# A decoder layer on eight cores: prompt attention with queries on partitions, put between projections and conv, and sample attention put between the gates

## What was changed

The work up to the output part is put in one list, which all engines follow. Groups come in the order 2, 1, 0. Attention is cut into 24 units (two blocks of 128 queries, four heads); the queries are on partitions. A unit has three steps on PE: scores S (a mask of 0 and -1e30 is added by a matmul with the identity, then q by k), transposes PT of the exponentials, and products PV with values to which a column of ones is attached. VectorE takes row maxima out of PSUM, ScalarE takes eight exponentials with the negated maximum as bias, VectorE copies the transposes out. Group 2's units run between group 1's projections, group 1's between group 0's, group 0's between the conv blocks. The first two groups write their results to DRAM, in float32 with maximum and denominator; they are read back and merged (VectorE and GpSimd) in the conv. The sample attention moves from the conv to the gates; a batch is four sequences together, keys and values arrive in 32 pieces with four buffers. The q, k and v weights are loaded in 9 pieces with five buffers. The host lays out inputs accordingly. The output part is the same.

Cut to its core (comments name the function):

```diff
-        PORD = (2, 1, 0)
+GORD = (2, 1, 0)
+        def u_info(u):                      # a unit: two query blocks (r, j), all four heads
+            v = u % 8
+            g = GORD[u // 8]
+            if g == 2:
+                return g, [(2 * v, 0), (2 * v + 1, 0)]
+            if g == 1:
+                return g, [(2 * (v % 2), v // 2), (2 * (v % 2) + 1, v // 2)]
+            return g, [(0, 2 * v), (0, 2 * v + 1)]
...
+        COST = {"qk": 3.5, "v": 0.9, "kp": 3.5, "vp": 0.9, "c": 5.2, "c0": 0.3, "ct": 0.2}
+        L = []
+        for bi in range(NB):
+            L += [("qk", 2, bi, 0), ("qk", 2, bi, 1)]
+        L += [("v", 2, idx) for idx in range(9)]
+        L += [("kp", 2, 0)] + [("vp", 2, r) for r in range(4)]
+        L += [("v", 2, idx) for idx in range(9, 17)]
+        for b in range(1, 4):
+            L += [("kp", 2, b)] + [("vp", 2, 4 * b + r) for r in range(4)]
+        for g in (1, 0):
+            groups = []
+            for u in range(8 * (1 - g), 8 * (1 - g) + 8):
+                groups += [[("S", u)], [("PT", u - 1)] if u else [], [("PV", u - 1)] if u else []]
+            fill = [("kp", g, 0)]
...
+            fill += [("qk", g, bi, 1) for bi in range(NB)] + [("qk", g, bi, 0) for bi in range(NB)]
...
+            fill += [("v", g, idx) for idx in range(17)]
+            L += spread(groups, fill, lambda x: COST[x[0]])
...
+        L += [("PT", 15), ("PV", 15)]
+        groups = []
+        for u in range(16, 24):
+            v = u - 16
+            groups += [[("S", u), ("RB", v)], [("PT", u - 1)] if v else [], ([("PV", u - 1)] if v else []) + ([("MG", v - 1)] if v >= 1 else []), [("YT", v - 2)] if v >= 2 else []]
+        groups += [[("PT", 23)], [("PV", 23), ("MG", 7), ("YT", 6)]]
+        fill = []
+        for i in range(4):
+            fill += [("c0", i)] + ([("ct", i - 1)] if i > 0 else []) + [("c", i, bi) for bi in range(NB)]
+        L += spread(groups, fill, lambda x: COST[x[0]])
+        L += [("ct", 3)]
+        sam = []
+        for bt in range(4):
+            sam += [[("sk", bt, q)] for q in range(3)] + [[("sk", bt, 3), ("se", bt)]]
+            sam += [[("stp", bt), ("sv", bt, 0)], [("sv", bt, 1)], [("sv", bt, 2)], [("sv", bt, 3), ("so", bt)]]
+        gates = [("g", f, bi) for f in range(8) for bi in range(5)]
+        for n, x in enumerate(gates):
+            L.append(x)
...
+            while at < len(sam) and at < (n + 1) * len(sam) / 38.0:
+                L += sam[at]
...
+        L += [("gf", 0), ("gf", 1)]
...
+            for h in range(4):              # pe_scores(u)
+                key = ("S", u, 0, h)
+                bank_free(key)
+                pe.matmul(ps[B.bank(key)], identb, masks[:, far:far + 512], start=True, stop=False, skip_group_check=True)
+            for blk, (r, j) in enumerate(blocks):
+                qsl, ksl = _sl(128 * d * j + r, 128, d), _sl(128 * d * j + r, 256, d)
+                for hf in range(2):
+                    for h in range(4):
+                        key = ("S", u, blk, h)
+                        m = pe.matmul(ps[B.bank(key)][:, 256 * blk:256 * blk + 256], qT[g][32 * h:32 * h + 32, hf, qsl], kT[g][32 * h:32 * h + 32, hf, ksl],
+                                      start=False, stop=(hf == 1), skip_group_check=True, tile_position=(32 * h, 0))
...
+            for blk in range(2):            # pe_pt(u)
+                key = ("PT", u, blk)
+                pe.wait_ge(S["ex"], 8 * u + 7 + blk)
+                bank_free(key)
+                pbf = ps[B.bank(key)].bitcast(BF16)
+                for h in range(4):
+                    for c in range(2):
+                        a = 2 * h + c
+                        m = pe.transpose(pbf[:, a * 128:(a + 1) * 128], P[:, blk, h, 128 * c:128 * c + 128], identb)
...
+                pe.wait_ge(S["ptd"], 2 * u + blk + 1)   # pe_pv(u)
...
+                for h in range(4):
+                    for c in range(2):
+                        m = pe.matmul(ps[B.bank(key)][:, 65 * h:65 * h + 65], PTt[:, blk, 2 * h + c, :], Vx[g][:, (j + c) * d + r, h, 0:65],
+                                      start=(c == 0), stop=(c == 1), skip_group_check=True)
...
+            for h in range(4):              # act_exp(u)
+                act.wait_ge(S["st"], 4 * u + 2 * (h // 2) + 2)
+                bank = ps[B.bank(("S", u, 0, h))]
+                for blk in range(2):
+                    act.activation(P[:, blk, h, :], bank[:, 256 * blk:256 * blk + 256], AF.Exp, bias=o_tile(u)[:, blk, 260 + h:261 + h], scale=SCALE).then_inc(S["ex"], 1)
...
+                if b1 == b0 + 1:            # dve_max(u), once for each pair of heads
+                    dve.tensor_reduce(row[:, :, 2 * pair:2 * pair + 2].rearrange("p j h -> p h j"), psall[:, 512 * b0:512 * b0 + 1024].rearrange("p (h j k) -> p h j k", h=2, j=2),
+                                      AX.X, ALU.max).then_inc(S["st"], 1)
...
+                dve.tensor_copy(PTt[:, blk], ps[B.bank(key)].bitcast(BF16).rearrange("p (a b) -> p a b", a=8)).then_inc(S["ptd"], 1)   # dve_pt(u)
...
-            dve.tensor_reduce(mxs[:, 0:1], psall[:, 2048:4096], AX.X, ALU.max).then_inc(S["smx"], 1)
+            dve.tensor_tensor(Sm[:, q, :], ps[B.bank(x)], mk, ALU.add).then_inc(S["sst"], 1)   # dve_sk
+            dve.tensor_reduce(mxs4[:, q:q + 1], Sm[:, q, :], AX.X, ALU.max).then_inc(S["sst"], 1)
...
+        def pool_p4():                      # where the conv begins
+            projections_over(pool)
+            for i in range(2):
+                pool.dma_start(out=wcv_t[i], in_=wcv[i].rearrange("p (s k c) -> p s k c", s=3, k=KC)).then_inc(S["d_wcv%d" % i], 16)
...
+            for i in range(4):
+                pool_kv(i)
...
+                elif x[0] in ("sk", "sv"):
+                    if KVN[x] + 4 < 32:
+                        pool.wait_ge(S["mm"], B.end(x))
+                        pool_kv(KVN[x] + 4)
+                elif x == ("sy", 3):
+                    pool.wait_ge(S["yae"], 16)
...
+                    pool.dma_start(out=Wo, in_=wo.rearrange("p (k c) -> p k c", k=KC)).then_inc(S["d_wo"], 16)
...
+                if x[0] in ("S", "PT") and x[1] < 24 and x[1] >= 1:    # sync engine: one cache copy each
+                    copy_at(B.end(x + ((1, 3) if x[0] == "S" else (1,))))
```

More of the change, by code:

```diff
@@ new lines, in build_program, with alloc_group @@
+        kT, qT, Vx = [None] * 3, [None] * 3, [None] * 3
+        def alloc_group(g):
+            kT[g] = ar.alloc(BF16, 2, 128 * DIL[g] + TP)
+            qT[g] = ar.alloc(BF16, 2, TP)
+            Vx[g] = ar.alloc(BF16, DIL[g] + 16, 4, 66)
+        alloc_group(2)
+        alloc_group(1)
+        Pb.append(ar.alloc(BF16, 2, 4, 256))
+        tabm = ar.alloc(F32, 2, T)
+        wr = [ar.alloc(BF16, 2048) for _ in range(5)]
+        rt = [ar.alloc(F32, 512) for _ in range(4)]
+        ok = [ar.alloc(F32, 2, 512) for _ in range(2)]
@@ new lines, in build_program @@
+        vst = [ar.alloc(F32, 256) for _ in range(2)]
+        ar.free(kT[1], qT[1], Vx[1])
+        xpr = [ar.alloc(BF16, KC, 512) for _ in range(2)]
+        tpr = [ar.alloc(F32, 2, 512)]
+        ar.free(*xpr, *tpr)
+        kT[1] = ar.alloc(BF16, 2, 512 + TP)
+        qT[1] = ar.alloc(BF16, 2, TP)
+        Vx[1] = ar.alloc(BF16, 20, 4, 66)
+        xq = ar.alloc(BF16, KC, 512)
+        tpr.append(ar.alloc(F32, 2, 512))
+        OS = [ar.alloc(F32, 2, 264) for _ in range(2)]
+        ar.free(kT[2], qT[2], Vx[2])
@@ new lines, in build_program @@
+        alloc_group(0)
+        ar.free(kT[1], qT[1], Vx[1], tabm, *wr, *rt, *ok, *vst, xq, tpr[1], *OS)
+        gt = [ar.alloc(F32, 512) for _ in range(4)]
+        hsb, ct = gt[0:2], gt[2:4]
+        ycT = ar.alloc(BF16, 4, T)
+        yaT = ar.alloc(BF16, 2, T)
+        Qbd = ar.alloc(BF16, 3, 2, NSEQ, 32)
+        smk = ar.alloc(BF16, 1536 + 4 * 512)
+        maskd = ar.alloc(F32, 4, 64)
+        kvr = [ar.alloc(BF16, 4096) for _ in range(4)]
+        wcv_t = [ar.alloc(BF16, 3, KC, 128) for _ in range(2)]
@@ L225, in build_program @@
+        O3 = [ar.alloc(F32, 3, 2, 264) for _ in range(2)]
+        yb = [ar.alloc(BF16, 2, 256) for _ in range(2)]
+        us = ar.alloc(F32, NSEQ, 10)
+        ust = ar.alloc(F32, 32)
+        cst = ar.alloc(F32, 512)
+        uext = ar.alloc(F32, 2 + TP)
+        ar.free(kT[0], qT[0], Vx[0])
         Wc = ar.alloc(BF16, 4, D)
@@ new lines, in spread @@
+        def spread(units, fill, cost):
+            total = sum(cost(x) for x in fill)
+            out, at, done = [], 0, 0.0
+            for n, group in enumerate(units):
+                out += group
+                while at < len(fill) and done < total * (n + 1) / len(units):
+                    done += cost(fill[at])
+                    out.append(fill[at])
+                    at += 1
+            return out + fill[at:]
+        COST = {"qk": 3.5, "v": 0.9, "kp": 3.5, "vp": 0.9, "c": 5.2, "c0": 0.3, "ct": 0.2}
@@ new lines, in build_program @@
+        assert at == len(sam)
+        if sy is not None:
```

(150 more changed lines are left out.)

1453 lines of the change are left out of this document (794 added, 659 removed), and 4 rows, old and new, of the table S.

## What the kernel has to compute

```python
def decoder_layer(x, pos, conv_prev, kv_prev, ...):
    z = x @ w_in                       # D_MODEL 1024 -> 3*512 conv | 3 groups x (q, k, v of 256) | 2*1024 gates
    gb, gc, hc = z[..., 0:512], z[..., 512:1024], z[..., 1024:1536]
    yc, conv_state = short_conv(gb, gc, hc, conv_prev, conv_w)      # gb * causal 3-tap conv of gc * hc
    for gi, (window, dil) in enumerate(((128, 1), (512, 4), (2048, 16))):
        q, k, v = ...                  # 4 heads of 64; rotary on q and k
        if kv_prev is None:            # prompt: each query sees 128 steps back at distance dil, and itself
            o, lse = dilated_attn_prompt(q, k, v, dil)
        else:                          # sample: 8 new tokens against the cache
            o, lse, kv = dilated_attn_sample(q, k, v, kv_prev[gi], dil, window)
    wts = softmax(stack(lses), axis=0)
    ya = sum(wts[g][..., None] * outs[g] for g in range(3))
    gates = sigmoid(z[..., -2048:] + b_gate)
    mixed = gates[..., :1024] * (yc @ w_conv_out) + gates[..., 1024:] * (ya @ w_attn_out)
    x1 = layer_norm(ALPHA * x + mixed @ w_o, ln1_g, ln1_b)
    x2 = layer_norm(ALPHA * x1 + square(relu(x1 @ w_up)) @ w_down, ln2_g, ln2_b)
    return x2, conv_state, kv_new      # kv_new: the caches moved on by the new tokens
```

## The kernel as it stood

| | us |
|---|---|
| median of 3 runs (lowest, highest) | 1511.23 (1509.63, 1511.37) |
| the profiled execution, and its span on the slowest core | 1512.16, 1511.1 |
| busy: PE, PE weight load, VectorE, ScalarE, GpSimd | 1205.7, 609.3, 680.3, 452.5, 220.1 |
| the spans of the eight cores | 1494.5 to 1511.1 |

### Its profile

The page is one execution under the profiler, slowest core; times in us unless marked ns, Lnnn a source line. Parts: engine busy times, 40 slices in busy tenths (PEclk is TensorE's granted clock), DMA queues, the critical chain, the costliest instruction groups (busy, mean ns, idle before and its releaser), DMA issues.

```text
span 1511.1 us, 22557 instructions; the slowest of 8 cores (1494.5 to 1511.1 us)
## 1 busy us (share of the span) xinstructions
PE 1205.7 (80%) x7148; PEld 609.3 (40%) x7248; DVE 680.3 (45%) x1163; ACT 452.5 (30%) x972; POOL 220.1 (15%) x194
## 2 busy tenths in 40 slices
PE   2629779787683668877846999898999999999993
PEld 1425436345231234443423444344444444444441
DVE  0205134552234333233222446885563553655888
ACT  0101433422336212112211333565214224122442
POOL 3205014023000201101000000432000000000244
PEclk9869669578555779889977999999999999999998
DMA  9992302247352999999297455845478687786212
GB/s 185 161 162 96 63 21 83 84 127 157 83 106 61 139 154 136 133 137 159 58 177 151 126 139 129 207 138 107 68 189 151 122 200 116 165 192 139 84 71 112
DMA packets 78725, 192.27 MB, mean 127 GB/s; under 512 B 5586, under 2 KB 44882, under 8 KB 75156
## 3 DMA queue, kind: packets, MB, share of 16 engines
q0 software_dynamic: 44736, 72.09, 33.4%
q1 hardware_dynamic: 33876, 118.72, 30.3%
HBM read 247.61 MB, written 102.57 MB: 232 GB/s over the span
## 4 chain that ended last, share of the span: by engine, by line
PE 63%; DMA 20%; issue 6%; DVE 5%; ACT 4%; POOL 1%; DVEq 0%; ACTq 0%; SPq 0%; POOLq 0%
PE ps L709 15%; PE ps L723 15%; PE ps L455 14%; DMA arena<-wcv 7%; DMA arena<-wg 5%; PE ps L524 4%; PE ps L553 4%; DMA arena<-wqk 3%; PE ps L689 3%; PE ps L497 2%; PE ps L605 2%; DMA v2048p<-arena 2%; DMA arena<-xpt 2%; PE ps L659 2%; DVE arena L974 1%
## 5 line engine op out<-in xcount | busy, mean ns | idle before, releaser
L455 PE MATMUL ps<-arena 128*128 128x512 bf16 (+2 forms) x1727 | 342.5, 355 | 111.1 <-DMA arena<-wcv 38.3
L455 PEld LDWEIGHTS ps<-arena 128*128 128x128 bf16 x1760 | 159.2, 102 | 282.2 <-issue 138.1
L709 PE MATMUL ps<-arena 128*128 128x512 bf16 (+1 forms) x1254 | 240.4, 347 | 2.7 <-ACT arena L903 0.9
L723 PE MATMUL ps<-arena 128*128 128x512 bf16 x1065 | 236.9, 379 | 5.0 <-DVE arena L1118 2.9
L1130 DVE TENSOR_TENSOR arena<-ps,arena 128x512 f32<-128x512 f32 x238 | 162.7, 690 | 36.4 <-DVE arena L1130 27.1
L709 PEld LDWEIGHTS ps<-arena 128*128 128x128 bf16 x1280 | 115.1, 98 | 122.8 <-issue 3.4
L723 PEld LDWEIGHTS ps<-arena 128*128 128x128 bf16 x1088 | 105.9, 98 | 130.2 <-issue 4.4
L913 ACT ACTIVATE arena<-ps 128x512 f32<-128x512 f32 (+1 forms) x160 | 82.1, 529 | 249.8 <-PE ps L709 249.6
L1118 DVE TENSOR_TENSOR arena<-arena 128x512 bf16<-128x512 f32 (+1 forms) x80 | 52.3, 653 | 152.4 <-ACT arena L913 152.4
L974 DVE TENSOR_TENSOR arena<-arena 128x256 bf16<-128x256 bf16 (+1 forms) x138 | 45.8, 348 | 151.2 <-ACT arena L784 148.4
L553 PE MATMUL ps<-arena 128*64 128x128 bf16 x384 | 66.5, 306 | 58.2 <-DVE arena L974 57.6
(11 more groups left out here) (114 smaller groups left out, 1189.3 us busy)
## 6 DMA issues: line engine op xcount, KB each, us to landing
kv2048s<-c SPq DMA_DIRECT2D x64, 1020.0 KB, 18.1
kv512s<-c SPq DMA_DIRECT2D x16, 1008.0 KB, 8.0
arena<-kc POOLq DMA_DIRECT2D x16, 832.0 KB, 24.5
arena<-vc POOLq DMA_DIRECT2D x16, 832.0 KB, 24.4
arena<-xm SPq DMA_DIRECT2D x17, 512.0 KB, 6.6
y<-arena SPq DMA_DIRECT2D x17, 512.0 KB, 2.6
arena<-wup POOLq DMA_DIRECT2D x8, 1024.0 KB, 15.6
arena<-wdn POOLq DMA_DIRECT2D x8, 1024.0 KB, 15.6
```

Of the source, the lines that this page charges most:

```text
L455: m = pe.matmul(ps[B.bank(key)][:, 0:n], w[:, kc, :], xsrc[:, kc, tok], start=(kc == 0), stop=(kc == KC - 1))
L709: m = pe.matmul(ps[B.bank(x)][:, 0:n], wup_t[G % 2][:, kc, fi * 128:(fi + 1) * 128], x1B[bi][:, kc, :], start=(kc == 0), stop=(kc == KC - 1))
L723: m = pe.matmul(ps[B.bank(key)][:, :], hid[G % 2][bi][:, fi, tt % 4 * 128:tt % 4 * 128 + 128], wdn_t[G % 2][:, fi, hf * 512:(hf + 1) * 512 ...
```

## Measured

Run time went down by 2.4%.

The changed kernel takes 1474.17 us (median of 4 runs, 1473.3 to 1477.82) against 1511.3 us beside it: ratio 0.9758, interval 0.9737 to 0.9779, so 2.4% faster. The profiled execution's slowest core has a span of 1476.7 us; its eight cores lie between 1438.7 and 1476.7 us, where those of the kernel before lay between 1494.5 and 1511.1 us, so the other cores gained more than the slowest. I had said 1290 us.

What follows compares the result with a forecast made beforehand. The prediction took PE to bound the kernel only after 945 us, with idling and slow running before. Terms 292 + 145 + 260 + 586 = 1283 us, with a little more waiting 1290 us, range 1220 to 1365.

Steps and rivals of the forecast that it cites:

- to the first matmul of the conv (own projections, then 16 units): Everything ahead of the conv: 100 us for the first projections plus 16 x 12 us for units, 292 us.
- Projections of the first group in the new order ready at 100 us: Start of kernel: own tokens first, weights in small pieces, no cache copies beside them; group 2's projections over at about 100 us.
- 16 units at 12 us each with their share of projections: Attention between projections of groups 1 and 0: 12 us per unit with its projections, banks held until the exponentials.
- Conv in 145 us: Conv stage: 126 us of old work, sample attention out, eight units in, first weights loaded only after the projections; 145 us.
- Gates in 260 us: Gates: 187 us of work plus about 45 us sample attention; loads about 250 us; taken as 260 against 255 us.
- Output part in 566 us, and 20 us for its weights: Last stage: 566 us as before, plus 20 us because output weights load only after the last sample batch; 586 us.
- The way to the slower side: All 24 units: in-order engines expose each unit's chain, PE clock falls, 10 us more each, about 1530 us; slower: chance 0.03.

## Looking back

### Why the prediction was wrong, though its direction was right

The change made the kernel 2.4% faster (1474.17 against 1511.3 us); the forecast was 1290 us. The main cause of the gain is the interleaving, without which there is none: with the same operations, but each group's attention units ahead of the projections or the conv instead of between them, the kernel took 1549.8 us, 5.1% slower than interleaved and 2.6% slower than the kernel before. Interleaved, PE is idle 271 us ahead of the output part at a granted clock of 0.85 of 2.4 GHz; with the interleaving undone it is idle 334 us at 0.80. In the kernel before it was idle 263 us at 0.79. So the new order makes up for the waits that the new attention brings with it, and what is gained on the kernel before is PE's busy time there, 666 to 616 us. By the clocks some 36 of these 50 us are the higher clock and some 14 us less work, an estimate.

The step that failed is what the forecast left for waiting. Up to the gates it gave 292 + 145 = 437 us. PE's busy time there was 406 us, so 31 us were left for all waits. It took 608 us, 202 of them idle. The forecast was a sum of four terms. Here each is set beside the same stretch of the slowest core after:

| stage | forecast, us | measured, us |
|---|---|---|
| to the first matmul of the conv (own projections, then 16 units) | 292 | 401 |
| conv with 8 units | 145 | 207 |
| gates with the sample attention | 260 | 260 |
| wait for the output weights, and output part | 586 | 608 |

- **Projections of the first group in the new order ready at 100 us.** It was 137 us. Up to 55 us PE is busy 23.61 us, the DMA is full at 180 GB/s, and PE waits 32.1 us for x in all. The rotary tables and the stores of k share the DMA with x there, which I left out; that these transfers cost the 37 us is argued, no run moved them. This term was an estimate without a row behind it.
- **16 units at 12 us each with their share of projections.** They took 264 us, 16.5 us each, and 19.1 us of this is the wait for the first conv weights, which the forecast had in the conv's term. PE's busy time alone was 185 us, 11.6 us a unit, so 12 us left next to nothing for the way from scores over maxima to exponentials, for which PE waited 46.5 us. With the 54 cache copies left out that are issued ahead of the output part, the stage took 233 us, and this wait was 21.4 us. The forecast weighed only engines: from the tenth unit on two 1 MB copies are called for in each unit, and a unit's maxima wait for the store of the unit two before, which lands up to 13 us after its issue with copies beside it. VectorE waited 82 us for such stores (72.4 us in one form of the maxima, 10.1 us in the other), and 35 us without those copies. With a tile of their own for the maxima the kernel got 20 us faster, with the maxima left out 24 us. What holds the stage at 233 us instead of 192 without the copies was not separated further.
- **Conv in 145 us.** This is the worst term for its size. It took 202 to 207 us with the copies, without those ahead of the output part, and with the caches' prefetch later, so the copies and the prefetch do not set it. I had added PE work only (126 us of the old conv, units in for sample attention out), and PE's busy time alone was 136 us. But a conv block passes from ScalarE to VectorE to ScalarE to VectorE, a unit does too, a merge adds VectorE, ScalarE and GpSimd, and each engine takes them in order. With all units ahead of the conv blocks, the conv blocks alone took 117 us, and units with their merges came some 15 us apart, so 8 of them about 120 us; interleaved, both took 207 us, not 145. With GpSimd's merges cut to almost nothing the stage takes 184 us. What the remaining 184 us split into, beyond the 7 us by which it was shorter without the maxima, was not separated.
- **Gates in 260 us.** Right in its number, in part by luck. From the first matmul of the gates to the last was 260 us, at a DMA share of 0.84 in the stage, and 235 us with the 54 copies left out, whose cost I had not priced here. And the 255 us of the kernel before with which I compared held 31 us of its conv and 16 us of its output part: its gates alone took 208 us, so the sample attention cost them 52 us, not 5.
- **Output part in 566 us, and 20 us for its weights.** The wait was 18.2 us, close to the forecast. The part itself took 590 us. I had taken its beginning before at 945 us, where its first matmul started at 929.1 us, so it had been 582 us and not 566; the other 8 us are new.
- **The way to the slower side** named the in-order chain as the danger, at 10 us a unit and with a low clock. The units did cost more than forecast, 4.5 us each in the first 16 and at most 8 us each in the conv, but not by this chain alone, as the copies and stores have their part. The clock did not fall, it rose, from 0.79 to 0.85.

Of the 76 us that interleaving saves, 41 us are lost when it is undone in the conv alone. There the stored results of the first two groups are read back, which takes 42 us. With the units in a row VectorE waits for this ahead of everything else, and PE has one wait of 43 us; with conv blocks between the units PE works through it. So some 43 of the 76 us may be this one transfer rather than the units' own hand-offs; no run took the two apart.

The copies are not the whole story either. With those left out that are issued ahead of the output part, the changed kernel gets 58 us faster and the kernel before 33 us, so they explain 25 us of the missing gain; without them the change would be worth 4.2%.

The Trainium skill, page "DMA: Bandwidth & Descriptors", section "Specifications", puts the HBM limit of a core at about 358 GB/s. This case stays below it: with 46 copies moved to the output part there was a stretch of 90 us in which only copies ran, at a DMA share of 0.95, and the slowest core moved 161 GB/s from HBM to HBM in it, so 322 GB/s read and written. No run here shows that this limit set the pace.

### What to carry to other kernels

Putting one stage's chain between another's matmuls pays when the chain, or a transfer that it waits for, is otherwise bare (76 us here). But cost the mix by all in-order engines, not by PE's work: of 117 us of conv blocks and about 120 us of units, which both pass between ScalarE and VectorE, the mix saved only some 30 us, though VectorE was busy 98 and ScalarE 59 of its 207 us. Set PE's busy time beside each term of a forecast and ask what the rest is enough for. Read the start of a stage from its first matmul. Don't let a value that the next step needs live in a buffer that waits for a store (20 us here). And bulk copies without a deadline are not free: place them by the DMA share of each stage, neither beside small stores that others wait for nor so densely at the end that the last stores queue behind them (1658.82 us here).

### What the runs showed of the hardware

- A 128x512 float32 multiply-add on VectorE with its inputs in SBUF takes 751 ns in the kernel before, and 841 to 928 ns in the mean with GpSimd's merges beside it; with those cut to 2 of 64 columns it was back at 752 ns. VectorE's 128x512 operations of the same blocks with one input in PSUM took 692 ns with the merges and without. By the Trainium skill, page "SBUF — State Buffer", section "SBUF: two separate sides", a VectorE operation with two SBUF inputs and a GpSimd operation that reads SBUF exclude each other at a shared port pair; the trace agrees.
- ScalarE's exponential over 128x256 from PSUM takes 475 ns in the mean with the bias of each query, where it took 390 ns in the kernel before without one; no run changed the bias alone.
- A row maximum over 128x1024 takes 1225 ns, over 128x512 681 to 693 ns; half of the 2287 ns that the kernel before needed for 128x2048 would have been 1144.
- A 264 KB store lands 2.1 to 13.0 us after its issue, the longest with 1 MB copies beside it.
- VectorE takes its work in order: with the units in a row it stood 35 us before a merge whose input was being read back, and PE waited 43 us for a copy that stood behind.
